# Mixer blocks reordered, rank marks moved into constants, and two opening loads exchanged between queues

## The diff under test

Three edits. At the start, SP's queue loads both tiles of x and the identity goes to the queue of ScalarE (ACT), where tile 1 of x was. In the output projection, block `mix(2, 1)` moves behind `mix(3, 0)`, so that all blocks of tile 0 come first. In routing, -1000 stands on the diagonal of the triangular matrix and 1000 is taken off the slot numbers, so a place that isn't taken never matches; two DVE instructions go (`no_slot` and its addition), the first match reads ranks from PSUM, and a copy of the ranks to SBUF comes after the first selection.

```diff
         def _(sp):
-            sp.dma_start(x_sb[:, 0, :], x_dram[0]).then_inc(x_in[0], 16)
-            sp.dma_start(ident, a["consts"][:, 0:P]).then_inc(ident_in, 16)
+            for t in range(TILES):
+                sp.dma_start(x_sb[:, t, :], x_dram[t]).then_inc(x_in[t], 16)
...
-            act.dma_start(x_sb[:, 1, :], x_dram[1]).then_inc(x_in[1], 16)
+            act.dma_start(ident, a["consts"][:, 0:P]).then_inc(ident_in, 16)
...
-            dve.wait_ge(chosen, 1)
-            done(dve.tensor_scalar(no_slot, taken, -NO_SLOT, NO_SLOT, ALU.mult, ALU.add))
             dve.wait_ge(rank_ps, 1)
-            done(dve.tensor_tensor(ranks[:, :, :], psum[:, 7, 0:64].rearrange("p (t e) -> p t e", t=TILES),
-                                   no_slot, ALU.add))
+            ranks_ps = psum[:, 7, 0:64].rearrange("p (t e) -> p t e", t=TILES)
...
-                    dve.tensor_tensor(weighted, of_quad(ranks[:, :, :]),
+                    opening = first_quad and q == 0
+                    dve.tensor_tensor(weighted, of_quad(ranks_ps if opening else ranks[:, :, :]),
                                       slot_no.unsqueeze(1).unsqueeze(1).broadcast_to([P, TILES, QUAD, SLOTS]),
                                       ALU.is_equal).then_inc(s["matched"], 1)
                     dve.wait_ge(s["matched"], n + 1)
                     scale_selection().then_inc(s["selected"], 1)
-                    if first_quad and q == 0:
+                    if opening:
+                        done(dve.tensor_copy(ranks[:, :, :], ranks_ps))
                         find_fullest()
...
             mix(2, 0, False, False)
-            mix(2, 1, False, False)
...
             pe.wait_ge(attnT_sb, 4)
-            for t in range(TILES):
-                mix(3, t, False, True)
+            mix(3, 0, False, True)
+            mix(2, 1, False, False)
+            mix(3, 1, False, True)
...
-    table[:, C_EARLIER:C_EARLIER + P] = np.triu(np.ones((P, P)), 1)
+    table[:, C_EARLIER:C_EARLIER + P] = np.triu(np.ones((P, P)), 1) - TAKEN * np.eye(P)
...
-    table[:, C_SLOT:C_SLOT + SLOTS] = np.arange(SLOTS)
+    table[:, C_SLOT:C_SLOT + SLOTS] = np.arange(SLOTS) - TAKEN
```

More of the change, by code:

```diff
@@ L63 @@
 BIAS_ROW = 384
-NO_SLOT = 1000.0
+TAKEN = 1000.0
 SECOND_HALF = 64
@@ L854, in _ @@
             one_hot(kept, top_2, second, first_top[:, :, 0:GROUPS])
-            taken, no_slot = row(6), row(9)
+            taken = row(6)
             done(dve.tensor_tensor(by_group(taken), best, second, ALU.add))
```

## The computation

```python
x = x + jnp.dot(jnp.concatenate([a, b], axis=-1), w_out[i])      # a: attention, b: pooling mixer
x = x + hier_moe(rms_norm(x, g_ffn[i]), w_r1[i], ...)            # top-1 group of 4, then top-2 of its 8 experts

# hier_moe
logits1 = jnp.dot(hf, w_r1) + b_r1                # (t, 4)
g_sel = jnp.argmax(logits1, axis=-1)
logits2 = jnp.einsum('td,gde->tge', hf, w_r2) + b_r2
l2 = jnp.take_along_axis(logits2, g_sel[:, None, None], axis=1)[:, 0]
top_v, top_i = lax.top_k(l2, 2)
gates = one_hot(g_sel) * p_g * inner              # two experts of each token have a gate that isn't zero
for g in range(4):
    hid = silu(einsum('td,edf->tef', hf, w_gate[g])) * einsum('td,edf->tef', hf, w_up[g]) * gates[:, g, :, None]
    y = y + einsum('tef,efd->td', hid, w_down[g])
```

## Where the time went without the edit

| | |
|---|---|
| time, median of 3 runs | 586.53 us (586.48 to 586.65) |
| profiled execution: own time, span | 587.02 us, 585.0 us |
| PE / DVE / ACT / POOL busy | 438.7 / 85.4 / 74.3 / 21.3 us |
| moved by DMA | 223.75 MB, mean 382 GB/s |
| chain that ended last | DMA 48%, PE 44%, SPq 2%, DVE 2%, issue 2%, ACT 1% |

### Its profile

How to read it: one execution, slowest core, us unless ns; L and a number is a source line. 1 busy time by engine, 2 the same in 40 slices (tenths; PEclk the granted TensorE clock), 3 DMA queues, 4 the chain that set the end, 5 groups by cost and what they waited for, 6 DMA issues and landing times.

```text
span 585.0 us, 6437 instructions
## 1 busy us (share of the span) xinstructions
PE 438.7 (75%) x2711; PEld 216.4 (37%) x2711; DVE 85.4 (15%) x246; ACT 74.3 (13%) x197; POOL 21.3 (4%) x42
## 2 busy tenths in 40 slices
PE   8999999998946874487548755764575686678993
PEld 7886554552412231124112311231123242444551
DVE  2005340630200110010001000100012120011116
ACT  4001142620101000000000000000000110021116
POOL 0108002000000000000000000000000000000000
PEclk9999999999968787877787777887878998899998
DMA  8998969679999999999999999999999999999941
GB/s 320 406 310 335 404 239 355 272 289 412 428 430 425 428 425 430 427 429 429 427 426 428 430 428 427 428 428 430 429 429 424 425 427 428 377 361 361 361 161 72
DMA packets 43226, 223.75 MB, mean 382 GB/s; under 512 B 4433, under 2 KB 21505, under 8 KB 32577
## 3 DMA queue, kind: packets, MB, share of 16 engines
q1 hardware_dynamic: 41472, 217.34, 91.5%
q0 software_dynamic: 1568, 5.52, 2.6%
q10 hardware_dynamic: 160, 0.53, 0.2%
HBM read 222.32 MB, written 1.06 MB: 382 GB/s over the span
## 4 chain that ended last, share of the span: by engine, by line
DMA 48%; PE 44%; SPq 2%; DVE 2%; issue 2%; ACT 1%; DVEq 0%; ACTq 0%
DMA ring<-in_w_down 20%; DMA ring<-in_w_up 18%; PE psum L1313 11%; DMA ring<-in_w_gate 9%; PE psum L1073 7%; PE psum L1293 5%; PE psum L1128 4%; PE psum L1438 3%; PE psum L1077 2%; PE psum L1266 2%; PE psum L1221 1%; PE psum L1393 1%; SPq L369 1%; DMA consts<-in_consts 1%; PE psum L1490 1%
## 5 line engine op out<-in xcount | busy, mean ns | idle before, releaser
L1313 PE MATMUL psum<-ring,bias_area 128*32 128x512 f32 x896 | 129.8, 736 | 93.3 <-DMA ring<-in_w_down 40.6
L1313 PEld LDWEIGHTS psum<-ring,bias_area 128*32 128x32 f32 x896 | 33.5, 130 | 170.1 <-issue 169.1
L1073 PE MATMUL psum<-hT,ring 128*128 128x256 f32 x192 | 42.1, 380 | 0.0
L1266 PE MATMUL psum<-pool_area,h_sb 128*128 128x128 f32 x256 | 35.7, 299 | 7.7 <-issue 7.0
L1266 PEld LDWEIGHTS psum<-pool_area,h_sb 128*128 128x128 f32 x256 | 33.9, 212 | 20.2 <-issue 18.5
L1438 PE MATMUL psum<-ring,bias_area 128*32 128x512 f32 x256 | 31.5, 649 | 10.5 <-DMA ring<-in_w_up 6.0
L1073 PEld LDWEIGHTS psum<-hT,ring 128*128 128x128 f32 x192 | 36.3, 190 | 5.4 <-issue 0.4
L1490 PE MATMUL psum<-ring,bias_area 128*128 128x512 f32 (+1 forms) x80 | 30.6, 517 | 0.4 <-ACT bias_area L575 0.4
L1128 PE MATMUL psum<-ring,hT 128*128 128x512 f32 x64 | 29.5, 599 | 0.0
L1393 PE MATMUL psum<-qk_area,pool_area 128*128 128x512 f32 x48 | 22.0, 601 | 5.4 <-DVE qk_area L929 5.4
L1293 PE MATMUL psum<-ring,bias_area 128*32 128x512 f32 x208 | 24.1, 595 | 0.7 <-ACT bias_area L546 0.7
(11 more groups left out here) (199 smaller groups left out, 318.0 us busy)
## 6 DMA issues: line engine op xcount, KB each, us to landing
ring<-in_w_down SPq DMA_DIRECT2D x32, 2048.0 KB, 17.8
ring<-in_w_gate SPq DMA_DIRECT2D x31, 2048.0 KB, 18.8
ring<-in_w_up SPq DMA_DIRECT2D x30, 2048.0 KB, 18.9
ring<-in_w_in SPq DMA_DIRECT2D x3, 2048.0 KB, 18.4
ring<-in_w_out SPq DMA_DIRECT2D x2, 2048.0 KB, 10.0
ring<-in_w_ple_gate SPq DMA_DIRECT2D x4, 1024.0 KB, 14.4
ring<-in_w_in SPq DMA_DIRECT2D x1, 1024.0 KB, 8.7
bias_area<-bias_by_distance POOLq DMA_DIRECT2D x1, 1024.0 KB, 9.9
```

Of the source, the lines that this page charges most:

```text
L1073: return pe.matmul(psum[:, chunk_bank[m], half:half + SEQ], w[c // 2][:, c % 2, P * m:P * m + P], hT[:, c, :], start=(c == 0 and m % 2 == ...
L1266: last = pe.matmul(psum[:, bank, P * (c % 4):P * (c % 4) + P], eighths(h_sb, t, c), select[:, t, :, :], start=(t == 0), stop=(t == 1))
L1313: last = pe.matmul(psum[SLOTS * e:SLOTS * e + SLOTS, bank, :], lhsT[:, SLOTS * e:SLOTS * e + SLOTS], slots[e][:, lo:lo + 512], start=start ...
```

## On the chip

New time over old: 0.9977, so close to no change.

| | before | after |
|---|---|---|
| time, median of 12 runs | 586.61 us | 585.77 us (585.30 to 586.73) |
| ratio, 95% interval | | 0.9977 (0.9967 to 0.9987) |
| profiled execution: span | 585.0 us | 583.6 us |
| PE / DVE / ACT / POOL busy | 438.7 / 85.4 / 74.3 / 21.3 us | 440.1 / 85.4 / 74.4 / 21.3 us |
| PE busy, 0 to 60 us | 57.73 us | 58.95 us |

The kernel became faster by 0.23%, 1.35 us by the ratio, with an interval from 0.8 to 1.9 us. The medians stand 0.84 us apart and the two profiled spans 1.4 us.

What follows compares the result with a forecast made beforehand. The prediction took TensorE to bound the kernel to 131 us and DMA almost to the end after that. Opening 0.8, output projection 0 and routing 0.2 made 1.0 us off 586.53, so 585.5 us, range 584.9 to 586.4.

Steps and rivals of the forecast that it cites:

- TensorE's lead before 131 us reaches the end one for one: Before 131 us: TensorE bounds; what it gains frees slots earlier and shifts the saturated DMA stream, reaching the end in full.
- the identity would land well before x and the gate would become x itself: Opening: tile 0 is transposed while tile 1 arrives, one 0.75 us gain product stays behind tile 1; start near 7.6 us.
- the first weights' query and key part limits the lead: Opening: it lands only at 8.8 us, first used about 0.86 us after the 8.95 us start; 0.8 us is kept.
- summing tile 0 before tile 1 in the output projection is worth nothing: Output projection: tile 0 summed 1.7 us earlier, but transposes stand behind TensorE's last block and ScalarE waited for them; 0.
- the routing without the separate addition is worth 0.2 us: Routing: a 0.26 us addition, start to start, leaves the path between ranks and first match; 0.2 us counted.
- The strongest way to the other side: Opening: tile 1 ahead delays first weights; projection 0.7 us later, end at 587.0 us; slower by more had chance 0.06.
- The sum of 1.0 us: Whole change: 0.8 for the opening, 0 for the output projection, 0.2 for routing, off 586.53 us.
- the range: Whole kernel: forecast time between 584.9 and 586.4 us, around 585.5 us.
- the limit that wasn't there: Opening: the query and key part of the first weights, landing at 8.8 us, lets only 0.8 us be kept.
- the gain stays within 0.2%: Whole kernel: change within the 0.2% bound, 1.2 us, given chance 0.56; faster by more 0.38, slower by more 0.06.

## Looking back

### Why the prediction was right, and which step of it missed

The main cause of the outcome is the opening. Before, tile 0 of x and the identity stood on one queue and tile 1 and the row gains on the other, so that all of them landed between 5.7 and 6.5 us, the identity last at 6.44, and TensorE idled 1.2 us. With both tiles on SP's queue ahead of the weights and the small loads on ScalarE's, identity and tile 0 landed by 4.9 us, tile 1 at 6.0, and the projection started at 7.82 us instead of 8.95. Tile 1 came no earlier than before (6.0 us both times): what came earlier were the identity, by 1.6 us, and tile 0, by 1.1, so that tile 0 was transposed while tile 1 arrived. That exchange alone gave a ratio of 0.9982 (0.9969 to 0.9995), about 1.1 us, of the 0.9977 (0.9967 to 0.9987), about 1.35 us, of the whole change.

That TensorE's lead before 131 us reaches the end one for one: right. In eight traces whose projection started anywhere from 7.8 to 13.7 us, the stretch from the first quad's gate matmuls to the end was 464.2 to 464.7 us long. For delays of several us this is plain; for a lead of 1.1 us the half microsecond by which the stretch varies is a good part, and with the two loads exchanged alone 0.8 us of 1.18 showed in the profiled span.

That the identity would land well before x and the gate would become x itself, with one gain product behind tile 1 and a start near 7.6 us: right that the wait for the identity goes and that tile 0 is transposed while tile 1 arrives, and 0.2 us early; but x did not become the gate. Tile 0 landed even before the identity (4.7 against 4.9 us), and TensorE waited for neither: the first transposes follow the warm-up matmuls, which end near 5.2 us, and those of tile 1 begin at 6.4 us, when it had been there since 6.0. The start was set by TensorE's 16 transposes and by VectorE's two gain products, back to back from 6.27 to 7.76 us. Two trials show that the identity's place alone is not the point. With the identity ahead of tile 1 on ScalarE's queue, the row gains behind tile 1 became the gate and the time rose to 590.31 us, against 587.07 before; with the small loads first there and tile 1 behind them, tile 1 landed at 11.1 us and the time was 592.03, against 587.12. What worked is the whole exchange: small loads alone on one queue, both tiles ahead of the weights on the other.

That the first weights' query and key part limits the lead, so that only 0.8 us can be kept: this is the step that failed. That part landed at 8.8 us or a little later, as forecast, but its first use was put 0.86 us behind the start of the projection. The four chunks of the projection ahead of it are eight matmuls, since 24 matmuls, listed as x24 in 5.45 us, stand for twelve chunks, and they take about 1.8 us. So its first use came at 9.6 us and it held up nothing. (By the forecast's own figures, 8.8 less 0.86 us, the limit would have been a lead of 1.0 us; it kept 0.8.) The lead at the start is 1.13 us between the two profiled traces, not 0.8. A little of that is chance: the old opening started the projection at 8.95, 8.62 and 8.68 us in three traces, the new one at 7.82 and 7.77, which makes 0.96 us between the means. The load that stands nearest to the new start is the first part of the first weights, which landed 5.9 us after its issue at 1.70 us, at 7.6, only 0.2 us ahead of the projection.

That summing tile 0 before tile 1 in the output projection is worth nothing: right, and for the reason given. Tile 0's sum came early, but TensorE's transposes stand behind the last block. Run alone the new block order left the stage from projection to router at 100.28 us to the hundredth; tile 1's transposes gained 0.14 us, which returned as a wait for ScalarE of 0.16.

That the routing without the separate addition is worth 0.2 us: right, 0.24. The stage from router to first gate matmuls fell from 11.43 to 11.19 us in both traces with the new routing. VectorE's match of ranks with slot numbers took 0.42 us from PSUM and 0.43 from SBUF, and the copy of the ranks (0.22 us) fell into idle time. By time, block order and routing together gave a ratio of 0.9989 (0.9975 to 1.0003), so this part rests on the positions in the traces.

The strongest way to the other side, that tile 1 ahead of the weights delays them: it didn't come. The first weights landed 5.9 us after their issue instead of 5.8 and the query and key part after 6.7 both times, so the first weights came no later.

The sum of 1.0 us became 1.2 to 1.4 in the traces (0.96 or 1.13, and 0.24), and 0.84 by the medians; the time of 585.77 us lies in the range. That the sum came close is partly luck: the limit that wasn't there took 0.55 us off the lead, and without it the forecast start of 7.6 us would have put the lead 0.2 us too high. The forecast found it a little more likely that the gain stays within 0.2% (1.2 us) than that it passes it; with 0.23% and an interval from 0.13% to 0.33% the runs don't decide this.

### What to carry to other kernels

Before a stream of bulk loads starts, list what the first instructions wait for in the order in which they wait, and put all of it ahead of the bulk, the large pieces on the bulk's own queue; a large first piece on the other queue, issued when the bulk is, shared the engines with it and came late (8.1 and 11.1 us instead of 6.0). Between two large pieces the order matters even where the last lands at the same time: one behind the other they were there at 4.7 and 6.0 us in the trace of the kernel after, side by side on two queues at 5.7 and 6.0 in that of the kernel before, and only the first way gives the compute engine something to do in between. Where the later part is bound by a load stream that the compute engine's releases start, a microsecond at the very start is worth about a microsecond at the end, while an operand made ready earlier is worth nothing if its consumer stands behind another instruction in its own queue. When a row counts merged instructions, work out how many stand for one statement before timing a use by it.

### What the runs showed of the hardware

How long a 512 KB load takes depended on what was issued beside it. Issued at 0.73 us on ScalarE's queue, beside the other tile on SP's queue, it landed 5.3 us later, and 4.0 us later where SP's queue began with the 64 KB identity instead; issued 0.5 us later there, against weights on the other queue, it took 6.9 us; at 1.79 us, 9.3 us; and at 1.18 us on the weights' own queue ahead of them, 4.8 us. From 5 to 8 us in the 9.3 us case it got 0.36 MB of 1.05. The Trainium skill, "DMA: Bandwidth & Descriptors", section "Issuing engines are not separate DMA queues", says that loads issued by different engines run on the same 16 engines and interleave; the shares of the two queues agree.

After a wait of 2.8 us at the start the granted clock fell from 1.00 to 0.50, and 16 transposes took 3.34 us instead of 1.96; after a wait of 1.2 us in the kernel before the transposes ran at full clock. In another run, with the identity ahead of tile 0 on SP's queue, the transposes took 421 ns each, the duration of the low clock (418 ns at a granted 0.50), while the clock column said 1.00. The first clock record of that trace stands at 9.8 us, and ahead of the first record the column shows 1.00: at the start of a trace the durations of equal instructions tell the clock more surely than that column.
